# Layer 1's second norm and layer 2's first products, put in another order

## What was changed

Three things are changed. Layer 1's last two groups of the second MLP product hold two and six hidden rows where both held four (`rows_of`), so half one and half two of the last group are 48 steps of three matmuls each, not 32, and two more weight tiles are streamed. In the norm, all of half two's product is made while half one is summed, centred and squared, and VectorE centres half two, chunk by chunk, between the scaling of half one; before, half two was centred after half one had been applied. In layer 2, rows gate 0 and a 0 fill the two slots of PSUM together, chunk by chunk, and ScalarE copies both to SBUF before the rms sum; before, row a 0 took the slot that VectorE had freed of gate 0. Scratch buffers move so that nothing collides.

```diff
-    NORM2 = (2, 1, 1)
+    NORM2 = (3, 3, 5)
...
+    def rows_of(self, g):
+        return range(4 * g, 4 * g + 4) if g < 6 else range(24, 26) if g == 6 else range(26, 32)
...
     def pe_project(self, t, g, half=None):
-        ks = range(4 * g, 4 * g + 4)
+        ks = self.rows_of(g)
...
         fill = self.pe_project(t, 7, 1)
-        for i in range(2):
-            self.pe_norm(t, 2 + i, self.squares2, fill, self.NORM2, "2")
-            drain(fill)
-            k.label(("apply 2", i))
+        self.norm.pe_sum(t, 2, self.total[:, 0:512])
+        advance(fill, self.NORM2[0])
...
+        advance(fill, self.NORM2[1])
...
+        for c in range(8):
+            advance(fill, self.NORM2[2])
...
+            self.norm.pe_square(t, 2, c, self.squares2[c % 3])
+        drain(fill)
+        k.label("last rows")
+        self.norm.pe_sum(t, 3, self.total[:, 512:1024])
+        for c in range(8):
+            self.norm.pe_square(t, 3, c, self.squares2[c % 3])
+        k.label("norm 2 done")
...
 # VectorE
-        for i in range(2):
-            self.dve_norm(v, 2 + i, self.mean2, self.root2, self.root_tmp2, "2", "ln2_g", LN_EPS, split_2)
-            self.dve_products(v, ("apply 2", i))
+        for c in range(8):
+            self.norm.dve_centre(v, 2, c, k.real(c)[:, first], self.mean2)
+            self.dve_products(v, ("square 2", 0, c))
+        self.dve_products(v, "last rows")
+        v.settle()
+        self.norm.dve_root(v, 2, self.root2, self.root_tmp2, LN_EPS)
+        self.norm.dve_scale(v, 2, 0, k.real(0)[:, first], "ln2_g", self.root2)
+        for c in range(8):
+            if c < 7:
+                self.norm.dve_scale(v, 2, c + 1, k.real(c + 1)[:, first], "ln2_g", self.root2)
+            self.norm.dve_centre(v, 3, c, k.real(c)[:, second], self.mean2)
+            split_2(c, first, k.real(c)[:, first])
+        v.settle()
+        self.norm.dve_root(v, 3, self.root2, self.root_tmp2, LN_EPS)
...
+            split_2(c, second, k.real(c)[:, second])
...
 # layer 2, TensorE
+    def pe_first(self, t):
...
+        for p, tile in products:
+            for c in range(8):
+                t.wait_ge(x2_ready, c + 1)
+                step(p, tile, 0, c)
+        for c in range(8):
+            t.wait_ge(x2_ready, 8 + c + 1)
+            for p, tile in products:
+                step(p, tile, 1, c)
+                ins = step(p, tile, 2, c)
+                if c == 7:
+                    k.close(t, ins, p, True)
+        self.pe_ones(t, ("rms",), self.total, self.ffn.x2_total, 14, self.rms_sum)
...
-        for c in range(2):
-            self.pe_gate(t, c)
+        self.pe_first(t)
+        k.label(("a", 0))
+        self.pe_gate(t, 1)
...
 # layer 2, ScalarE, act_gate
         if c == 0:
+            for name, out in (("gate", self.sig), ("a", self.u_pad[:, 0, CONV2 - 1:])):
+                p = self.k.products[name, 0]
+                a.wait_ge(*p.done)
+                a.copy(thirds_of(out), self.k.view(p), inc=p)
             self.act_root(a, ("rms",), self.rms, 1, D)
-        a.wait_ge(*p.freed)
+            a.wait_ge(self.gate_scaled, 1)
+        else:
+            a.wait_ge(*p.freed)
...
 # layer 2, VectorE, dve_gate
         if c == 0:
             self.dve_root(v, ("rms",), self.rms, self.M[2], 1, D)
-        v.settle()
-        v.tt(thirds_of(self.sig), k.view(p), thirds_of(self.rms), ALU.mult, inc=p)
+            v.wait_ge(*p.freed)
+            v.tt(self.sig, self.sig, self.rms, ALU.mult, inc=self.gate_scaled)
...
+        if c == 0:
+            v.wait_ge(*p.freed)
+            v.tt(u, u, self.sig, ALU.mult)
```

More of the change, by code:

```diff
@@ L34 @@
 N_BLOCKS = (
-    8 * (1 + 4 * 4 + 4) + 2 * 8 * 8 + 2 * 8 * 32 + 2 * 8 * 4
+    8 * (1 + 4 * 4 + 4) + 2 * 8 * 8 + 2 * 8 * 32 + 2 * 8 * 5
     + 8 * 14 + 4 * 2 * 2 + 8 * 3 + 8 * 8 + 3 * 8 * 22
@@ L905, in __init__ @@
         self.mean, self.root, self.root_tmp, *self.squares = halves(1, 4) + halves(1, 5) + halves(0, 4)
-        own = [h for part in range(2) for slot in (2, 3) for h in halves(part, slot)]
-        self.mean2, self.root2, self.root_tmp2, self.squares2, self.part2 = own[0], own[1], own[2], own[3:6], own[6:8]
+        self.mean2, self.root2, *self.part2 = [self.tmp[:, i, 512 * j:512 * j + 512] for i in range(2) for j in range(2)]
+        *self.squares2, self.root_tmp2 = [core.x_plain[:, 1, c, META + 512:META + S] for c in range(4)]
         self.x_again = [s(f"x_landed{i}") for i in range(4)]
@@ L926, in sp @@
         for i in range(2):
-            k.load(d, k.at["apply 2", i][0])
+            k.load(d, k.at[("last rows", "norm 2 done")[i]][0])
             d.wait_ge(self.meta, 16)
@@ L1025, in pe @@
         fill = self.pe_project(t, 7, 1)
-        for i in range(2):
-            self.pe_norm(t, 2 + i, self.squares2, fill, self.NORM2, "2")
-            drain(fill)
-            k.label(("apply 2", i))
+        self.norm.pe_sum(t, 2, self.total[:, 0:512])
+        advance(fill, self.NORM2[0])
+        k.label(("sum 2", 0))
+        advance(fill, self.NORM2[1])
+        k.label(("mean 2", 0))
+        for c in range(8):
+            advance(fill, self.NORM2[2])
+            k.label(("square 2", 0, c))
+            self.norm.pe_square(t, 2, c, self.squares2[c % 3])
[5 more added lines that the diff above has]
+        k.label("norm 2 done")
     def act_products(self, a, name):
@@ L1048, in act_products @@
             if j >= 6:
-                a.wait_ge(*k.products["ff2", (j - 6) // 4, 7, None].done)
+                group = next(g for g in range(8) if j - 6 in self.rows_of(g))
+                a.wait_ge(*k.products["ff2", group, 7, None].done)
             a.copy(h, r, inc=self.h_rounded)
@@ L1086, in act @@
         a.wait_ge(*k.products["ff1", FF1 - 1, None].done)
+        a.wait_ge(self.h_ready, self.h_done(FF1 - 1))
         for c in range(8):
@@ L1102, in apply_2 @@
                 a.act(self.part2[c % 2], x, ACT.Square, inc=self.x2_square)
-        for i in range(2):
-            self.act_norm(a, 2 + i, self.squares2, self.mean2, self.root2, "2", LN_EPS, apply_2)
-            self.act_products(a, ("apply 2", i))
+        first, second = slice(0, 512), slice(512, 1024)
+        self.norm.act_mean(a, 2, self.mean2)
+        self.act_products(a, ("sum 2", 0))
+        self.act_products(a, ("mean 2", 0))
+        for c in range(8):
+            self.norm.act_square(a, 2, c, k.real(c)[:, first], self.squares2)
+            self.act_products(a, ("square 2", 0, c))
+        self.act_products(a, "last rows")
+        self.norm.act_guess(a, 2, self.root2, LN_EPS)
+        self.norm.act_mean(a, 3, self.mean2)
+        for c in range(8):
+            a.wait_ge(self.norm.scaled, 8 * 2 + c + 1)
+            apply_2(c, first, k.real(c)[:, first])
+            self.norm.act_square(a, 3, c, k.real(c)[:, second], self.squares2)
+        self.act_products(a, "norm 2 done")
+        self.norm.act_guess(a, 3, self.root2, LN_EPS)
+        for c in range(8):
+            a.wait_ge(self.norm.scaled, 8 * 3 + c + 1)
+            apply_2(c, second, k.real(c)[:, second])
     def dve_products(self, v, name):
@@ L1206, in split_2 @@
                 v.tt(self.total2[:, real], self.total2[:, real], self.part2[c % 2], ALU.add, inc=self.x2_total)
-        for i in range(2):
-            self.dve_norm(v, 2 + i, self.mean2, self.root2, self.root_tmp2, "2", "ln2_g", LN_EPS, split_2)
-            self.dve_products(v, ("apply 2", i))
+        first, second = slice(0, 512), slice(512, 1024)
+        v.settle()
+        self.dve_products(v, ("sum 2", 0))
+        self.dve_products(v, ("mean 2", 0))
+        for c in range(8):
[5 more added lines that the diff above has]
+        self.norm.dve_scale(v, 2, 0, k.real(0)[:, first], "ln2_g", self.root2)
+        for c in range(8):
+            if c < 7:
+                self.norm.dve_scale(v, 2, c + 1, k.real(c + 1)[:, first], "ln2_g", self.root2)
+            self.norm.dve_centre(v, 3, c, k.real(c)[:, second], self.mean2)
+            split_2(c, first, k.real(c)[:, first])
+        v.settle()
+        self.norm.dve_root(v, 3, self.root2, self.root_tmp2, LN_EPS)
+        self.norm.dve_scale(v, 3, 0, k.real(0)[:, second], "ln2_g", self.root2)
+        for c in range(8):
+            if c < 7:
+                self.norm.dve_scale(v, 3, c + 1, k.real(c + 1)[:, second], "ln2_g", self.root2)
+            split_2(c, second, k.real(c)[:, second])
 PIECES2 = [(0, 400, (0, 1, 2, 3)), (400, 384, (4, 5, 6)), (784, 256, (7, 8))]
@@ L1260, in __init__ @@
         self.rope_landed, self.rms_sum, self.rms_guess = s("rope_landed"), s("rms_sum"), s("rms_guess")
-        self.gate_sig = s("gate_sigmoid")
+        self.gate_sig, self.gate_scaled = s("gate_sigmoid"), s("gate_scaled")
         self.row_square, self.row_total = s("latent_square"), s("latent_total")
@@ L1427, in pe_gate, with step @@
         self.pe_in(t, ("gate", c), 512 + c * P)
-        if c == 0:
-            self.pe_ones(t, ("rms",), self.total, self.ffn.x2_total, 14, self.rms_sum)
```

(41 more changed lines are left out.)

## What the kernel has to compute

```python
# end of layer 1 (D_FF = 4096 hidden rows, 32 blocks of 128)
x = layer_norm(ALPHA * x + squared_relu_mlp(x, w_ff1, w_ff2), ln2_g, ln2_b)
# start of layer 2: 16 meta tokens in front, 4 of padding kept behind, 1044 columns in the kernel
h = concatenate([meta, x, pad])
n = rms_norm(h, mix_norm_g)
z = n @ w_in                      # a 512, gate 512, c_q 384, c_kv 256, k_r 32 channels
a, gate, c_q, c_kv, k_r = split(z)
u = a * sigmoid(gate)
u = causal_depthwise_conv(u, conv_w, conv_b)      # 31 taps
u = silu(layer_norm_2(u, conv_ln_g, conv_ln_b))
# then low-rank attention on c_q, c_kv, k_r; its output and u are projected, and an MLP follows
```

## Baseline

| | |
|---|---|
| time, median of 3 runs | 3878.3 us (3875.3 to 3882.01) |
| the profiled execution: its time, its span | 3880.52 us, 3878.7 us |
| PE busy | 3551.8 us, 92% of the span |
| DVE busy | 1759.1 us, 45% |
| ACT busy | 1117.7 us, 29% |
| POOL busy | 1064.8 us, 27% |
| chain that ended last | PE 80%, DVE 12%, ACT 5%, issue 2%, DMA 1% |
| granted TensorE clock, mean | 0.948 |

### One profiled run, no edit

The page is one execution under the profiler, slowest core; times in us unless marked ns, Lnnn a source line. Parts: engine busy times, 40 slices in busy tenths (PEclk is TensorE's granted clock), DMA queues, the critical chain, the costliest instruction groups (busy, mean ns, idle before and its releaser), DMA issues.

```text
span 3878.7 us, 39260 instructions
## 1 busy us (share of the span) xinstructions
PE 3551.8 (92%) x16326; PEld 2841.7 (73%) x16326; DVE 1759.1 (45%) x1812; ACT 1117.7 (29%) x1421; POOL 1064.8 (27%) x1136
## 2 busy tenths in 40 slices
PE   8988889999999689999999999999878999999697
PEld 6655667888887488555588998998766777777576
DVE  3566553222223678576455544544644223344413
ACT  3333242111111522334531111111324222332332
POOL 4111343232233133000023433443322211221053
PEclk9999999999999799899899999999989999999599
DMA  3000211111111211000111111111120110000132
GB/s 115 22 27 22 98 55 60 49 46 48 49 49 51 73 47 39 11 6 6 50 44 39 44 49 44 50 44 50 38 88 27 66 60 33 33 33 28 49 133 96
DMA packets 55897, 191.17 MB, mean 49 GB/s; under 512 B 6804, under 2 KB 7188, under 8 KB 55208
## 3 DMA queue, kind: packets, MB, share of 16 engines
q1 hardware_dynamic: 55720, 188.66, 13.7%
HBM read 171.78 MB, written 16.86 MB: 49 GB/s over the span
## 4 chain that ended last, share of the span: by engine, by line
PE 80%; DVE 12%; ACT 5%; issue 2%; DMA 1%; SPq 0%; DVEq 0%; ACTq 0%; POOL 0%; POOLq 0%
PE psum L263 21%; PE psum L265 21%; PE psum L264 21%; PE psum L136 14%; DVE work L96 2%; DVE res L96 2%; DVE res L105 1%; DVE mix L105 1%; ACT L124 1%; ACT res L124 1%; PE psum L296 1%; ACT work L124 1%; DVE work L114 1%; DVE u_padded L96 1%; PE psum L134 1%
## 5 line engine op out<-in xcount | busy, mean ns | idle before, releaser
L96 POOL TENSOR_TENSOR w_lo<-w_raw,w_hi 128x256 fp32r<-128x256 f32 x1132 | 1064.6, 971 | 2778.9 <-ACT w_hi L129 2778.9
L263 PE MATMUL psum<-x_hi,w_hi 128*128 128x512 f32 (+2 forms) x3448 | 1305.7, 379 | 84.9 <-DVE x_lo L96 31.8
L264 PE MATMUL psum<-x_lo,w_hi 128*128 128x512 f32 (+2 forms) x3448 | 1253.9, 364 | 0.0
L265 PE MATMUL psum<-x_hi,w_lo 128*128 128x512 f32 (+2 forms) x3448 | 1251.5, 363 | 0.0
L263 PEld LDWEIGHTS psum<-x_hi,w_hi 128*128 128x128 f32 x3448 | 658.2, 191 | 207.6 <-issue 67.7
L129 ACT CAST w_hi<-w_raw 128x1024 fp32r<-128x1024 f32 x283 | 296.3, 1049 | 1699.8 <-PE psum L265 1669.7
L264 PEld LDWEIGHTS psum<-x_lo,w_hi 128*128 128x128 f32 x3448 | 659.1, 191 | 96.8 <-issue 21.3
L265 PEld LDWEIGHTS psum<-x_hi,w_lo 128*128 128x128 f32 x3448 | 656.6, 190 | 84.3
L263 PE MATMUL psum<-h_hi,w_hi 128*128 128x512 f32 x864 | 345.3, 400 | 32.9 <-issue 10.4
L265 PE MATMUL psum<-h_hi,w_lo 128*128 128x512 f32 x864 | 342.9, 397 | 0.0
L264 PE MATMUL psum<-h_lo,w_hi 128*128 128x512 f32 x864 | 340.5, 394 | 0.0
(11 more groups left out here) (248 smaller groups left out, 3400.8 us busy)
## 6 DMA issues: line engine op xcount, KB each, us to landing
w_raw<-w_dram SPq DMA_DIRECT2D x283, 512.0 KB, 3.2
res<-spill SPq DMA_DIRECT2D x4, 1044.0 KB, 8.8
res<-x_dram SPq DMA_DIRECT2D x8, 512.0 KB, 9.5
res<-x_dram SPq DMA_DIRECT2D x4, 1024.0 KB, 8.0
spill<-res SPq DMA_DIRECT2D x1, 4096.0 KB, 12.1
spill_a<-mix SPq DMA_DIRECT2D x8, 512.0 KB, 2.6
res<-spill_a SPq DMA_DIRECT2D x4, 1024.0 KB, 7.9
x_plain<-spill SPq DMA_DIRECT2D x4, 1024.0 KB, 11.4
```

The costliest lines, as they stand in the source:

```text
L96: self.mark(self.e.tensor_tensor(out, a, b, op), inc)
L263: t.e.matmul(out, whi, xhi, start=k == 0, stop=False, skip_group_check=True)
L264: t.e.matmul(out, whi, xlo, start=False, stop=False, skip_group_check=True)
L265: ins = t.e.matmul(out, wlo, xhi, start=False, stop=last_k, skip_group_check=True)
```

## Expected

The prediction took a chain between TensorE and VectorE, not one engine's throughput, as the bound where the change acts. It summed 6 + 2 + 12 + 2.5 + about 5 = 28 us, giving 3850 us, between 3839 and 3864 us.

## On the chip

The kernel needs nearly the same time, 0.38% less.

The changed kernel takes 3862.5 us (median of 7 runs, 3857.8 to 3871.1) where the kernel before takes 3878.3 us. The ratio is 0.9962, with a 95% interval of 0.9951 to 0.9974: faster by 15.8 us.

The account below looks back on a forecast made before the run.

Parts of the forecast that it names:

- Forecast for a 0: Layer 2's start: all of VectorE's 12.13 us wait for row a 0 goes, counted as 12 us in the sum.
- The rms root: Layer 2's start: gate 0 and a 0 end with the norm's last split, so the root comes 2 us sooner still.
- Gate 1: Layer 2, behind a 0: gate 1 is ready in time, which takes the 2.46 us wait; 2.5 us in the sum.
- The pace of half one's application: In the norm: VectorE sets the pace, eight chunks at about 2.8 us with half two's centring in them.
- The wait for squares: In the norm, ahead of half two's root: VectorE's 8.85 us wait shrinks to about 4 us.
- The norm: Half one's total ready some 11 us sooner; last split near 1346 instead of 1351.7, a gain of 6 us.
- The later rows: Layer 2 rows before attention: TensorE's lead is kept and more waiting goes, about 5 us.
- The way to the other side: VectorE's later serial work delays the second half, TensorE stays at low clock through side-by-side rows: 3890 us; slower had chance 0.04.

## Afterwards

### Why the prediction was right in its direction and its main term, and too large in its sum

The measured gain is 15.8 us, with 3862.5 us inside the forecast range of 3839 to 3864 us but near its slow end; 28 us and 3850 us were forecast (the terms make 27.5).

**The main cause of the gain.** Before, row a 0 could start only when VectorE had read gate 0 out of PSUM, after the rms root, and VectorE then waited 12.13 us for it. The timeline of PE, before, shows the other side of that wait, at the first matmul of a 0:

```profile
1369.76 0.66 PE L263 MATMUL psum<-x_hi,w_hi 128*128 128x348 f32 x1 [10.18 <-DVE work L96]
```

TensorE stood for 10.18 us until VectorE had read gate 0, and 14.4 us later VectorE had a 0; TensorE's granted clock was 0.50 from 1370 to 1375 us, so a part of that row ran at 1.2 GHz. With gate 0 and a 0 filled side by side, chunk by chunk as the norm's last chunks come, both waits are gone. This part of the change by itself (the two rows side by side, ScalarE's copies of both, the old norm and groups) took the kernel from 3879.1 to 3865.8 us; all the rest by itself (new norm order, new groups) gave 3876.0 us, within noise. The Trainium skill says, in Perfetto Trace Analysis under "Matmuls", that independent matmul groups should rotate through different PSUM banks so that their evacuation overlaps the next group's matmuls. This case's trace agrees: a 0 in a slot of its own took VectorE's wait from 12.13 us to none.

**Terms that held.** Leads are of the changed kernel's first trace over the kernel before. Forecast for a 0 was the whole wait, 12 us: measured 12.1 us (the lead grew from 4.5 to 16.6 us). The rms root was to gain 2 us beside the norm: measured 2.8. Gate 1 was to gain 2.5 us: measured 1.6. The pace of half one's application (its scaling and splitting, eight chunks), with half two's centring in it, was forecast at 2.8 us a chunk: between the norm's two roots lie 29.05 us, less a 2.7 us root and a 4.36 us wait, which is 22.0 us or 2.75 a chunk. The wait for squares ahead of half two's root was to shrink from 8.85 to about 4 us, and shrank to 4.36.

**The norm, the first step that failed.** It was to bring the last split 6 us sooner, since half one's total would be ready 11 us sooner. The total came 7.8 us sooner (its last sum started at 1253.54 us, not 1261.38), and the last split 1.7 us. The changed kernel was traced a second time; reckoned from hidden row 29's low part, which lies ahead of the change, half two's root gains 2.7 us there. The new norm order and groups, with the old start of layer 2, brought attention's first score 2.8 us sooner. Two things went wrong. The first is an oversight: VectorE must wait for all of half two's product before it applies half one, and TensorE has to do the same matmuls up to there however the rows are grouped. What the six-row group takes from half one's product it adds to half two's, so the earlier total is worth nothing at the root. With the groups put back to four and four, the root of half one came no later but 1 to 2 us sooner, and the first score of attention about 3 us sooner (368.7 us after row 29, not 371.5 and 371.9). The whole kernel took 3860.1 us beside 3859.6 us, no difference clear of noise. The second is a new wait: a row of the two-row group is 12 matmuls, and VectorE, which had just made hidden row 29's low part (from 1171.79 us), did not free a bank in time, so TensorE stood for 1.98 us. Where the rest of the 3 us arises is open. What remains of the norm's gain comes from the new order, which centres half two beside the application of half one, against a later start of that application (1301.11 us where it was 1283.37). On top of the new start of layer 2 that order is worth 3.6 us at the first score (368.7 us after row 29, where the new start alone has 372.3), and the new groups take about 3 of them back.

**The later rows, the second step that failed.** They were to gain about 5 us more, because TensorE would keep its lead. They gained 1.9 us (from 18.2 at gate 1 to 20.1 at the first score). TensorE's lead was of no use, for a row needs a slot that VectorE must free: ahead of one row, at 1422.62 us, TensorE stood for 7.13 us until VectorE freed it, where it had stood for 2.21 us ahead of the same row. In the stretch behind a 0 VectorE was busy for 51.33 of 54 us and TensorE for 46.49, where it had been 45.70 and 52.09. The stage changed its bottleneck. And not all waits of VectorE for TensorE went: the longest of the later rows was 3.45 us before and is 3.79 us after.

**What the sum left out.** The forecast took attention, some 325 us behind the change, as fixed. In the first trace it took 331.9 us at a granted clock of 0.89, not 324.6 at 0.91, and only 13.6 of 20.1 us reached the end of the span. The same kernel traced once more reached attention equally early and took 324.5 us at 0.92; six executions of five kernels spread from 324.5 to 335.1 us, longest where the clock was lowest. Attention and all behind it took about 2315 us in three of the six and 2322 us in the others, and the changed kernel shows both, so the longer one can come without a cause in the change. That chance alone made it come here is not shown: it stands in three of four traces with gate 0 and a 0 side by side and in none of the two without, and that start by itself gained 19.3 us ahead of attention but 13.4 us by the medians. Four further runs of the changed kernel had a median of 3859.6 us. The terms that the change itself moved add up to 1.7 + 2.8 + 12.1 + 1.6 + 1.9 = 20.1 us, where 28 had been forecast.

**The way to the other side** that was named was 3890 us, by a later start of VectorE's serial work and a low clock through the side-by-side rows. The first is seen: VectorE starts half one's application 17.7 us later, but the interleaved centring pays for it. Of the second only the part ahead of these rows is: TensorE's granted clock is 0.57 from 1301 to 1326 us, and 0.96 from 1326 to 1350 us, where the side-by-side rows run.

### What to carry to other kernels

Ask of a product that a busy engine waits for: was it the data or only the PSUM slot that kept it from starting? Here two rows filled together in the two slots, with two ScalarE copies of about 1 us each that free both for what follows, took away a wait of 12 us; what the filling and the copies are worth apart was not measured. When work is moved from one half of a computation to another, look for the barrier behind both halves; if that barrier needs both, an earlier start of the first half is worth nothing. And to judge a gain of a few us in a kernel with a long stage whose clock varies, compare milestones ahead of that stage, from an unchanged point, and not the end of the span.

### What the runs showed of the hardware

Attention, with the same instructions, took from 324.5 to 335.1 us in six executions, longer where its granted clock was lower, 0.92 to 0.87. The low level of the clock is not one of idle time alone here. In the changed kernel's first trace TensorE stood for 3.47 us ahead of attention's first score, at a granted clock of 1.00 from 1541 to 1543 us:

```profile
1543.29 0.67 PE L136 MATMUL psum<-x_hi 96*128 96x400 f32 x1 [3.47 <-ACT x_hi L129]
```

Windows over the 20 us from there:

```profile
1543.30:1563.30 20.00, 18.86 (x48) 10.29 (x48) 6.35 (x10) 3.87 (x7) 0.00 (x0) 0.50 0.00 1
```

TensorE is shown busy for 18.86 of 20 us, with 48 matmuls only, and the granted clock is 0.50, 1.2 GHz, throughout. In the norm the low clock stands where TensorE does idle, the 25 us from 1301 to 1326:

```profile
1301.00:1326.00 25.00, 13.99 (x15) 3.80 (x16) 23.13 (x35) 20.86 (x35) 0.00 (x0) 0.57 0.06 21
1326.00:1350.00 24.00, 23.44 (x132) 21.12 (x131) 17.62 (x26) 18.62 (x28) 0.00 (x0) 0.96 0.24 91
```

The Trainium skill, in TensorE: Matmul & The Clock Gate under "What's actually happening", says that the gate is set by how busy the array has been recently. The two windows of the norm agree with it, 0.57 at 13.99 of 25 us busy and 0.96 at 23.44 of 24; by busy time alone the window of attention does not, 0.50 at 18.86 of 20.
